# A transformer block on eight cores: shift and scale made in two blocks of 512 channels, and the token loads issued by ScalarE

## The chip, the cores and the metric

The kernel runs as one program on the 8 cores of one Trainium2 chip. Each core makes the output of its own 128 latent tokens and exchanges nothing with the others. The time is that of the device in microseconds (us), taken on the slowest core. Smaller is better. An engine runs its own list of instructions in order and waits on semaphores where the list says so. The engines are TensorE (PE in the profile, with its weight loads as PEld), VectorE (DVE), ScalarE (ACT), GpSimd (POOL) and SyncE (SP, here only a queue that issues transfers).

## The reference, cut to what matters

```python
silu_c, silu_cc = silu(c), silu(c_ctx)               # latent tokens use c, context tokens c_ctx
mod   = silu_c  @ ada_w + ada_b                      # 1024 -> 6 x 1024: sh1, s1, g1, sh2, s2, g2
mod_c = silu_cc @ ada_w + ada_b
h  = rmsnorm(x,   norm1_g) * (1 + s1)  + sh1
hc = rmsnorm(ctx, norm1_g) * (1 + cs1) + csh1
u_pool, q, k, v, gate_pool, gate_na = split(h @ w_in)
k_ctx, v_ctx = split(hc @ w_in[:, KV])
na   = neighbourhood_attention(rope(norm(q)), norm(q), rope(norm(k)), v, norm(k_ctx), v_ctx, rpb)
pool = pool_mixer(u_pool)
merged = sigmoid(gate_pool) * (pool @ w_branch_pool) + sigmoid(gate_na) * (na @ w_branch_na)
x = x + g1 * (merged @ w_out)
x = x + g2 * (relu(rmsnorm2(x) * (1 + s2) + sh2) @ w1) ** 2 @ w2
```

All of it is float32 and D is 1024. The first two of the six modulation vectors, the shift sh1 and the scale s1, are needed before any projection of h can begin.

## The kernel before, in words

A core holds T = 640 tokens: three blocks of 128 latent tokens (its own and its two neighbours') and 256 context tokens. They stand transposed in `xT`, as KD = 8 tiles of 128 channels by 640 tokens. Matmuls run on float32 values split into a high part (a cast to fp32r) and a low part (the rest), three matmuls for each product (`three`, L474 to L477). Weights come in 512 KB units of 128 x 1024 (`raw`). ScalarE casts the high part `w_hi` (L806) and VectorE subtracts for `w_lo` (L991). A ring of 8 slots holds units, more from the gates on. The order of units is K (`U_K`, 4), Q (4), V (4), pooling P (4), gates (16), then branches, output and MLP.

The modulation weights come in two kinds. `ada_t`, 16 tiles of 512 KB, gives shift and scale of the first norm. They are split as the units are (`t_high` on ScalarE at L822, `t_low` on VectorE at L1045) and multiplied on TensorE (`ada1`). In flight are 8 of them, and 4 high parts. `ada_r`, 32 tiles, gives the four other vectors. VectorE alone multiplies and sums these (`sum_to`, L1011 and L1005), with 4 in flight.

The head of the kernel is this. SyncE issues c, the first part of the constants, the 8 token tiles, and then `ada_t`. ScalarE squares the token tiles (L815) and VectorE adds them (L1035). TensorE sums over channels (L543). VectorE makes the inverse root and puts it on diagonals. TensorE spreads these over partitions (L550) and ScalarE copies the result to `rms_inv` (L829).

From there the work goes by channel tile k = 0 to 7, written out by hand on each engine. Two `ada_t` tiles give the shift and the scale of the 128 channels of k. VectorE copies that row out of PSUM (`copy_row`, L1039), TensorE turns it into columns (`turn_ada1`, L535), and VectorE adds the bias and makes the gain (`modulate`, L1065 and L1069). `normalise` (L1058) multiplies the tokens by `rms_inv`. ScalarE applies gain and shift (L835). VectorE casts `hi_h` (L1081) and subtracts `lo_h` (L1083), and TensorE adds tile k to the K projection of all five token blocks (15 matmuls, `narrow(U_K, ...)`). In its list TensorE turns the row of k + 1 and multiplies the `ada_t` tiles of k + 2 ahead of tile k. VectorE's list has, between these steps, the low parts of K's units and 11 sums of `ada_r` (`R_WITH_K`, `R_SUMMED`). SyncE's queue has the `ada_r` loads between the others, and each of these waits until VectorE has used its place.

After the K projection ScalarE squares the five K blocks (L846). VectorE first takes the low parts of the four Q units (`split_to(U_V)`), then makes head sums (L1102), an inverse root and `kz` (L1132). Only then come the low parts of the first V units, on which the V projection waits. TensorE does Q in between. The rest of VectorE's rotations follow (up to `q_ready`), and then sums and low parts in turn. The pooling projection, the attention by heads beside the gates, the output projection and the MLP come after that.

## Time and profile before

| | |
|---|---|
| runs | 352.33, 354.33, 360.17 us (median 354.33) |
| the profiled execution | 352.03 us, span of its slowest core (core 5) 350.3 us |
| spans of the other cores | 342.7 to 350.0 us |
| TensorE busy in the span | 309.1 us (88%) |
| VectorE busy | 275.8 us (79%) |
| ScalarE busy | 196.5 us (56%) |
| transfers | 90.35 MB, 258 GB/s in the mean |
| the chain that ended last | PE 56%, DVE 25%, DMA 11%, ACT 3% |

The busy share is a mean over stages. The chain of work that ended last names, at each moment, the engine whose work the end was waiting for. Times in the rows are us from the start of the span, those of core 5 throughout.

### The profile page before, as it was taken

How to read it: one execution, taken by the hardware profiler on the slowest of the kernel's cores; microseconds unless marked ns; L12 is line 12 of the kernel's file. 1: busy time of each engine (PE TensorE's matmuls, PEld its weight loads, DVE VectorE, ACT ScalarE, POOL GpSimd, SP SyncE). 2: the span in 40 equal slices, each digit the busy share in tenths (PEclk: the TensorE clock that was granted, in tenths of full speed). 3: DMA queues.
4: the chain of work that ended last, by engine and by line, in shares of the span. 5: the costliest groups of instructions: out<-in, count | busy, mean ns of one | idle time of the engine just before them, and what ended most of it. 6: DMA issues, size and time to landing. Idle time of an engine off the chain costs nothing.

```text
span 350.3 us, 3862 instructions; the slowest of 8 cores (342.7 to 350.3 us)
## 1 busy us (share of the span) xinstructions
PE 309.1 (88%) x1396; PEld 242.4 (69%) x1396; DVE 275.8 (79%) x393; ACT 196.5 (56%) x254; POOL 18.5 (5%) x32
## 2 busy tenths in 40 slices
PE   0189987997299999889999999999999999999995
PEld 0156765775188889867777886568788888887754
DVE  0678999979999835757667789885899977977882
ACT  3676644267306046156656586741978858767840
POOL 2000000000000000089100000000000000000000
PEclk9999999899778888868888888887689999999998
DMA  7999968699900698699999958819599999999911
GB/s 182 313 346 335 333 191 237 203 255 324 327 5 1 186 293 302 179 322 334 326 346 312 344 179 233 299 33 298 218 281 311 347 314 357 322 319 352 339 60 60
DMA packets 26230, 90.35 MB, mean 258 GB/s; under 512 B 3042, under 2 KB 4194, under 8 KB 26212
## 3 DMA queue, kind: packets, MB, share of 16 engines
q1 hardware_dynamic: 26212, 90.11, 80.4%
q8 instruction: 11, 0.18, 0.2%
q14 instruction: 7, 0.06, 0.0%
HBM read 89.58 MB, written 0.52 MB: 257 GB/s over the span
## 4 chain that ended last, share of the span: by engine, by line
PE 56%; DVE 25%; DMA 11%; ACT 3%; SPq 2%; issue 2%; DVEq 0%; ACTq 0%
PE ps L475 14%; PE ps L476 13%; PE ps L477 13%; DVE w_lo L991 9%; DMA raw<-in_units 8%; DVE acc L1011 4%; DMA ada_t<-in_ada_t 3%; PE ps L657 3%; PE ps L642 2%; DVE w_lo L1045 2%; DVE ada_lo L1045 2%; PE ps L650 2%; DVE xT L1058 1%; PE ps L739 1%; SPq L387 1%
## 5 line engine op out<-in xcount | busy, mean ns | idle before, releaser
L991 DVE TENSOR_TENSOR w_lo<-raw,w_hi 128x1024 fp32r<-128x1024 f32 x112 | 132.0, 1226 | 13.2 <-ACT w_hi L806 13.2
L806 ACT ACTIVATE w_hi<-raw 128x1024 fp32r<-128x1024 f32 x112 | 116.3, 1062 | 45.1 <-DMA raw<-in_units 44.4
L475 PE MATMUL ps<-w_hi,hi_h 128*128 128x512 f32 x88 | 38.2, 434 | 12.3 <-DVE w_lo L991 12.3
L1011 DVE SCALAR_TENSOR_TENSOR acc<-ada_r,c_silu,acc 128x1024 f32<-128x1024 f32 x30 | 38.4, 1279 | 3.8 <-DMA ada_r<-in_ada_r 2.9
L476 PE MATMUL ps<-w_hi,lo_h 128*128 128x512 f32 x88 | 37.2, 422 | 0.0
L477 PE MATMUL ps<-w_lo,hi_h 128*128 128x512 f32 x88 | 36.8, 418 | 0.0
L475 PEld LDWEIGHTS ps<-w_hi,hi_h 128*128 128x128 f32 x88 | 18.2, 207 | 18.3 <-DVE w_lo L991 13.8
L475 PE MATMUL ps<-w_hi,aT_hi 128*128 128x512 f32 x64 | 25.8, 403 | 1.7 <-DVE aT_lo L1301 1.0
L475 PE MATMUL ps<-w_hi,h_hi 128*128 128x512 f32 x64 | 26.9, 420 | 0.0
L477 PE MATMUL ps<-w_lo,h_hi 128*128 128x512 f32 x64 | 26.1, 408 | 0.0
L476 PE MATMUL ps<-w_hi,h_lo 128*128 128x512 f32 x64 | 26.1, 408 | 0.0
L476 PE MATMUL ps<-w_hi,aT_lo 128*128 128x512 f32 x64 | 25.0, 390 | 0.0
L477 PE MATMUL ps<-w_lo,aT_hi 128*128 128x512 f32 x64 | 25.0, 390 | 0.0
L835 ACT ACTIVATE xT<-xT,mod,gain 128x384 f32<-128x384 f32 (+1 forms) x16 | 9.7, 651 | 22.9 <-DVE gain L1069 22.9
L477 PEld LDWEIGHTS ps<-w_lo,hi_h 128*128 128x128 f32 x88 | 18.4, 209 | 4.0
L476 PEld LDWEIGHTS ps<-w_hi,lo_h 128*128 128x128 f32 x88 | 18.3, 208 | 3.5
L527 PE MATMUL ps<-w_hi,c_parts 128*4 128x256 f32 x64 | 18.2, 314 | 0.1
L543 PE MATMUL ps<-pack,xsum 128*128 128x1 f32 x10 | 2.3, 351 | 16.5 <-DVE xsum L1035 16.5
L475 PEld LDWEIGHTS ps<-w_hi,aT_hi 128*128 128x128 f32 x64 | 12.0, 188 | 6.8 <-DVE w_lo L991 2.7
L475 PE MATMUL ps<-w_hi,own_hi 128*128 128x512 f32 x32 | 15.7, 490 | 0.3 <-DVE w_lo L991 0.3
L475 PEld LDWEIGHTS ps<-w_hi,h_hi 128*128 128x128 f32 x64 | 12.9, 202 | 3.4 <-issue 0.9
L476 PEld LDWEIGHTS ps<-w_hi,h_lo 128*128 128x128 f32 x64 | 12.9, 201 | 2.8 <-issue 0.2
(188 smaller groups left out, 561.5 us busy)
## 6 DMA issues: line engine op xcount, KB each, us to landing
raw<-in_units SPq DMA_DIRECT2D x112, 512.0 KB, 9.5
ada_r<-in_ada_r SPq DMA_DIRECT2D x32, 512.0 KB, 10.2
ada_t<-in_ada_t SPq DMA_DIRECT2D x8, 512.0 KB, 11.3
raw<-in_ada_t SPq DMA_DIRECT2D x8, 512.0 KB, 11.7
xT<-in_xT SPq DMA_DIRECT2D x8, 320.0 KB, 8.0
bias<-in_bias SPq DMA_DIRECT2D x8, 192.0 KB, 7.9
pack<-in_pack SPq DMA_DIRECT2D x1, 771.0 KB, 13.9
xn<-in_x SPq DMA_DIRECT2D x1, 512.0 KB, 9.7
```

Source lines behind the costliest of these rows:

```text
L475: mm(o, xh, wh, start=first, stop=False)
L476: mm(o, xl, wh, start=False, stop=False)
L477: return mm(o, xh, wl, start=False, stop=last)
L527: mm(o, c, ada_hi[n % ADA_RING][:, w], start=(4 * half + e == 0), stop=False)
L642: mm(bank[2 * n][:, HALF - LAT:HALF], qrT[r, j, :], kT[r, j, 0:LAT], start=True, stop=True)
L650: last = nc.tensor.transpose(flat[:, 4 * HALF + t * P:4 * HALF + (t + 1) * P], prob[:, h % 2, t * P:(t + 1) * P], ident[:, :])
L657: last = mm(bank[2 * (h % 2) + 1][:, CTX:CTX + HD], probT[:, h % 2, t * P:(t + 1) * P], v[:, t, h * HD:(h + 1) * HD], start=(t == 0), stop ...
L806: fn(w_hi[s][:], raw[s][:], ACT.Copy).then_inc(hi_done, 1)
L835: fn(xT[:, k, x], xT[:, k, x], ACT.Identity, bias=mod1[:, k, c:c + 1], scale=gain1[:, k, c:c + 1]).then_inc(h_full, 1)
L991: TT(w_lo[s][:], raw[s][:], w_hi[s][:].bitcast(F32), ALU.subtract).then_inc(lo_done, 1)
L1011: ins = STT(out=acc[:, m, :], in0=src, scalar=c_silu[:, k, 0:1], in1=acc[:, m, :], op0=ALU.mult, op1=ALU.add)
L1045: TT(ada_lo[n % T_RING][:], ada_t[n % T_RING][:], ada_hi[n % ADA_RING][:].bitcast(F32), ALU.subtract)\
```

## The change

Shift and scale are no longer made tile by tile but in two blocks, of channels 0 to 511 and 512 to 1023. The `ada_t` tiles are laid out anew for it. Tile n of a block now holds 128 input channels by 512 shift and 512 scale channels, and 8 tiles make a block (4 channel tiles k). TensorE multiplies each with four matmuls of 512 columns in place of eight of 256. Block 0 is wholly multiplied, copied out (the shift row by VectorE, the scale row by ScalarE), turned (8 small matmuls) and made into gains before K's tile 0. The 8 tiles of block 1 are multiplied ahead of K's tiles 1, 2 and 3, and block 1 is turned ahead of tile 4.

The 8 token loads leave SyncE's queue and are issued by ScalarE ahead of all its other work, so that SyncE issues the first 8 `ada_t` tiles right after the constants. The cast `hi_h` goes from VectorE to ScalarE. Of the `ada_r` sums, 4 stay within K (11 before). The other 7 are spread behind it, and their loads in SyncE's queue with them.

The diff, cut to its core (without constants, declarations and the new place of `mod_row` in SBUF):

```diff
@@ SyncE
-        for n in range(KD):
-            sp.dma_start(xT[:, n, :], a["xT"][n]).then_inc(d_x[n], 16)
+        load_t(BLOCK_T)
+        load_unit(U_K)
+        load_t(4)
+        load_unit(U_K + 1)
+        load_t(4)
+        load_unit(U_K + 2)
+        load_unit(U_K + 3)
         sp.wait_ge(acc_zero, 2)
         sp.dma_start(acc[0:1, GATE1:GATE2 + 1:GATE2 - GATE1, :], a["ada_row"]).then_inc(d_row, 16)
-        load_t(2)
-        for k in range(1, KD):
-            load_t(2)
-            if k % 2:
-                load_unit(U_K + k // 2)
-            load_r(R_WITH_K[k])
+        load_r(4)
         sp.wait_ge(ada_t_used, ADA_T)
...
         load_r(2)
         for u in range(U_V + 2, U_GP):
             load_unit(u)
-            load_r(1)
-        load_r(R_EARLY - next_r)
+            load_r(2)
+        load_r(20 - next_r)
@@ TensorE
+        def ada1(n):
+            b, kk = n // BLOCK_T, n % BLOCK_T
+            if kk == 0 and b:
+                pe.wait_ge(shift_row, b)
+                pe.wait_ge(scale_row, b)
+            pe.wait_ge(t_lo_done, n + 1)
             for m in range(2):
+                o, w = bank[5 + b + m][0:4, :], slice(m * HALF, (m + 1) * HALF)
+                mm(o, c_parts[:, kk, :], ada_hi[n % ADA_RING][:, w], start=(kk == 0), stop=False)
+                last = mm(o, c_parts[:, kk, :], ada_lo[n % T_RING][:, w], start=False, stop=(kk == BLOCK_T - 1))
+            last.then_inc(ada_t_used, 1)
+
+        def turn_ada1(b):
+            pe.wait_ge(shift_row, b + 1)
+            pe.wait_ge(scale_row, b + 1)
+            for m in range(2):
+                for k in range(KB_HALF):
+                    c = 2 * (KB_HALF * m + k)
+                    last = mm(bank[5 + b][:, c:c + 2], mod_row[:, m, k * P:(k + 1) * P], sel[0:4, :], start=True, stop=True)
             last.then_inc(mod1_ps, 1)
...
-        ada1(0, (0,))
+        ada1(0)
+        ada1(1)
         for t in range(NT):
             pe.wait_ge(diag_ready, t + 1)
             last = mm(flat[:, t * P:(t + 1) * P], ones[:, :], diag[:, t, :], start=True, stop=True)
         last.then_inc(rb_ps, 1)
-        ada1(0, (1,))
+        for n in range(2, BLOCK_T):
+            ada1(n)
         turn_ada1(0)
-        ada1(1)
+        pe.wait_ge(ms_ready, 1)
 
         def before_k(k):
-            if k + 1 < KD:
-                turn_ada1(k + 1)
-            if k + 2 < KD:
-                ada1(k + 2)
+            for n in ((), (8, 9, 10), (11, 12, 13), (14, 15))[k] if k < 4 else ():
+                ada1(n)
+            if k == 4:
+                turn_ada1(1)
@@ ScalarE
+        for n in range(KD):
+            act.dma_start(xT[:, n, :], a["xT"][n]).then_inc(d_x[n], 16)
...
+        def scale_row_out(b):
+            act.wait_ge(ada_t_used, BLOCK_T * (b + 1))
+            if b:
+                act.wait_ge(mod1_ps, b)
+            fn(mod_row[:, 1, :], bank[6 + b][0:4, :], ACT.Copy).then_inc(scale_row, 1)
+
+        def hidden_in(k):
             act.wait_ge(xr_done, k + 1)
+            act.wait_ge(gain_ready, k // KB_HALF + 1)
             for x, c in SPANS:
                 fn(xT[:, k, x], xT[:, k, x], ACT.Identity, bias=mod1[:, k, c:c + 1],
                    scale=gain1[:, k, c:c + 1]).then_inc(h_full, 1)
+            act.wait_ge(h_full, 2 * k + 2)
+            fn(hi_h[:, k, :], xT[:, k, :], ACT.Copy).then_inc(h_hi_done, 1)
+
+        t_high(0, 2)
+        act.wait_ge(ms_ready, 1)
+        fn(rt[:, 0:NT], ms[:, 0:NT], ACT.Sqrt).then_inc(root_done, 1)
+        t_high(2, 4)
+        act.wait_ge(rb_ps, 1)
+        fn(rms_inv[:, :], flat[:, 0:T], ACT.Copy).then_inc(rb_copied, 1)
+        t_high(4, 8)
+        scale_row_out(0)
+        split_to(U_K + 1)
+        hidden_in(0)
+        t_high(8, 11)
+        hidden_in(1)
+        split_to(U_K + 2)
+        t_high(11, 14)
+        hidden_in(2)
+        t_high(14, 16)
+        hidden_in(3)
+        scale_row_out(1)
+        for k in range(4, KD):
             if k % 2 == 0:
                 split_to(U_K + k // 2 + 1)
-            if k + 3 < KD:
-                t_high(k + 3)
+            hidden_in(k)
@@ VectorE (its list for K before: see the loop at L1079)
+        def shift_row_out(b):
+            dve.wait_ge(ada_t_used, BLOCK_T * (b + 1))
+            if b:
+                dve.wait_ge(mod1_ps, b)
+            V.tensor_copy(mod_row[:, 0, :], bank[5 + b][0:4, :]).then_inc(shift_row, 1)
...
+        def modulate(b):
+            ks = slice(KB_HALF * b, KB_HALF * (b + 1))
+            dve.wait_ge(mod1_ps, b + 1)
+            for m in range(2):
+                c = 2 * KB_HALF * m
+                own.done(TT(by_block(mod1)[:, m, ks], bank[5 + b][:, c:c + 2 * KB_HALF].rearrange("p (k c) -> p k c", c=2),
+                            ada_b[:, 0:16].rearrange("p (m k) -> p m k", k=KD)[:, m, ks].unsqueeze(2)
+                            .to_broadcast([P, KB_HALF, 2]), ALU.add))
+            own.wait()
+            STT(out=gain1[:, ks, :], in0=by_block(mod1)[:, 1, ks], scalar=1.0,
+                in1=norm_g[:, 0, ks].unsqueeze(2).to_broadcast([P, KB_HALF, 2]), op0=ALU.add, op1=ALU.mult)\
+                .then_inc(gain_ready, 1)
+
+        def hidden_low(k):
+            dve.wait_ge(h_hi_done, k + 1)
+            TT(lo_h[:, k, :], xT[:, k, :], hi_h[:, k, :].bitcast(F32), ALU.subtract).then_inc(h_done, 1)
+
+        t_low(2, 6)
         dve.wait_ge(rb_copied, 1)
         normalise(0)
+        t_low(6, 8)
+        shift_row_out(0)
+        normalise(1)
+        normalise(2)
         modulate(0)
+        split_to(U_K + 1)
+        normalise(3)
+        t_low(8, 9)
+        hidden_low(0)
+        t_low(9, 11)
+        normalise(4)
+        hidden_low(1)
+        split_to(U_K + 2)
+        t_low(11, 14)
+        hidden_low(2)
+        normalise(5)
+        t_low(14, 16)
+        hidden_low(3)
+        shift_row_out(1)
+        normalise(6)
+        normalise(7)
+        modulate(1)
+        for k in range(4, KD):
             if k % 2 == 0:
                 split_to(U_K + k // 2 + 1)
+            hidden_low(k)
+            sum_to(k - 3)
         split_to(U_V)
...
+        sum_to(R_IN_K + 1)
         for t in range(NT):
             head_sums(t)
...
             if t:
                 split_to(U_V + 2 + t)
+                sum_to(R_IN_K + 2 + t)
...
-        sum_to(R_FIRST + 5)
-        split_to(U_P + 2)
-        sum_to(R_FIRST + 8)
-        split_to(U_GP)
+        for n in range(4):
+            sum_to(R_IN_K + 6 + 2 * n)
+            split_to(U_P + 1 + n)
+        sum_to(18)
```

## Rows read from the trace of the kernel before

**Rows 1.** Lines of VectorE, 31 to 82 us: xcount, busy us, mean ns, idle before.
```profile
L1011 DVE SCALAR_TENSOR_TENSOR acc<-ada_r,c_silu,acc 128x1024 f32<-128x1024 f32 x10 | 12.7, 1274 | 0.2
L1083 DVE TENSOR_TENSOR lo_h<-xT,hi_h 128x640 fp32r<-128x640 f32 x8 | 6.6, 826 | 0.3
L991 DVE TENSOR_TENSOR w_lo<-raw,w_hi 128x1024 fp32r<-128x1024 f32 x5 | 6.1, 1219 | 0.0
L1058 DVE TENSOR_TENSOR xT<-xT,rms_inv 128x640 f32<-128x640 f32 x7 | 5.7, 820 | 0.0
L1081 DVE CAST hi_h<-xT 128x640 fp32r<-128x640 f32 x8 | 3.8, 479 | 2.4 <-ACT xT L835 2.4
L1039 DVE COPY mod_row<-ps 4x256 f32<-4x256 f32 x7 | 2.8, 406 | 0.9 <-PE ps L528 0.9
```

**Rows 2.** Windows: stretch, its us, each engine's busy us (instructions), clock, DMA share, GB/s.
```profile
10.00:20.00 10.00, 3.40 (x16) 2.93 (x17) 7.34 (x9) 7.00 (x8) 0.00 (x0) 1.00 1.00 321
20.00:30.00 10.00, 8.46 (x39) 5.66 (x38) 7.90 (x20) 7.03 (x10) 0.00 (x0) 1.00 0.97 339
60.00:70.00 10.00, 8.43 (x39) 6.44 (x40) 9.90 (x16) 2.98 (x5) 0.00 (x0) 0.83 0.72 224
```

**Rows 3.** Timeline of ScalarE: start us, us, instruction, [idle before it <-releaser].
```profile
0.73 1.28 ACT L810 ACT_TABLE_LOAD   x1 [0.73 <-PEq L1414]
...
14.80 0.74 ACT L815 ACTIVATE xsq<-xT 128x640 f32<-128x640 f32 x1 [0.21 <-DMA xT<-in_xT]
16.40 1.06 ACT L822 ACTIVATE w_hi<-ada_t 128x1024 fp32r<-128x1024 f32 x1 [0.86 <-DMA ada_t<-in_ada_t]
24.31 0.70 ACT L829 ACTIVATE rms_inv<-ps 128x640 f32<-128x640 f32 x1 [1.51 <-PE ps L550]
69.86 1.21 ACT L835 ACTIVATE xT<-xT,mod,gain 128x384 f32<-128x384 f32 x2 [4.84 <-DVE gain L1069]
147.75 1.06 ACT L806 ACTIVATE w_hi<-raw 128x1024 fp32r<-128x1024 f32 x1 [7.96 <-DMA raw<-in_units]
```

**Rows 4.** Timeline of TensorE, its waits in the brackets.
```profile
16.54 2.27 PE L543 MATMUL ps<-pack,xsum 128*128 128x1 f32 x10 [16.54 <-DVE xsum L1035]
21.77 2.50 PE L550 MATMUL ps<-diag,pack 128*128 128x128 f32 x10 [1.04 <-DVE diag L1055]
26.48 1.01 PE L535 MATMUL ps<-pack,mod_row 4*128 4x2 f32 x4 [0.51 <-DVE mod_row L1039]
28.66 0.41 PE L527 MATMUL ps<-w_hi,c_parts 128*4 128x256 f32 x1
28.88 0.41 PE L528 MATMUL ps<-ada_lo,c_parts 128*4 128x256 f32 x1
...
72.70 0.60 PE L535 MATMUL ps<-pack,mod_row 4*128 4x2 f32 x4
77.33 0.50 PE L475 MATMUL ps<-w_hi,hi_h 128*128 128x512 f32 x1
80.64 0.39 PE L477 MATMUL ps<-w_lo,hi_h 128*128 128x512 f32 x1
95.59 0.79 PE L475 MATMUL ps<-w_hi,hi_h 128*128 128x512 f32 x1 [6.70 <-DVE w_lo L991]
130.58 0.40 PE L618 MATMUL ps<-hi_h,w_hi 128*128 128x256 f32 x1
```

**Rows 5.** Timeline of SyncE's queue: when each issue began.
```profile
1.63 4.80 SPq L387 DMA_DIRECT2D xT<-in_xT  x8
...
69.39 4.05 SPq L382 DMA_DIRECT2D raw<-in_units  x6
...
114.84 0.33 SPq L369 DMA_DIRECT2D ada_r<-in_ada_r  x1
```

**Rows 6.** Timeline of VectorE, behind the K projection.
```profile
81.84 4.62 DVE L991 TENSOR_TENSOR w_lo<-raw,w_hi 128x1024 fp32r<-128x1024 f32 x4
113.54 5.44 DVE L1011 SCALAR_TENSOR_TENSOR acc<-ada_r,c_silu,acc 128x1024 f32<-128x1024 f32 x4
```

More of the change, by code:

```diff
@@ L72 @@
 ADA_R = 4 * KD
-R_WITH_K = (0, 0, 1, 1, 1, 2, 2, 4)
-R_SUMMED = ((0, 1), (0, 2), (0, 3), (4, 5), (6, 7), (0, 7), (0, 7), (0, 7))
-R_FIRST = sum(R_WITH_K)
-R_EARLY, R_BEFORE_HEADS = 20, 24
+BLOCK_T = KD
+KB_HALF = KD // 2
+R_IN_K, R_BEFORE_HEADS = 4, 24
 F32 = mybir.dt.float32
@@ L815, in _, with t_high @@
             fn(xsq[:, k % 2, :] if k else xsum[:, :], xT[:, k, :], ACT.Square).then_inc(sq_done, 1)
-        def t_high(k):
-            for n in (2 * k, 2 * k + 1):
+        def t_high(first, last):
+            for n in range(first, last):
                 act.wait_ge(d_t[n % T_RING], 16 * (n // T_RING + 1))
@@ L1035, in _, with t_low @@
             TT(xsum[:, :], xsum[:, :], xsq[:, k % 2, :], ALU.add).then_inc(xsum_done, 1)
-        def copy_row(k):
-            dve.wait_ge(ada_t_used, 2 * (k + 1))
-            V.tensor_copy(mod_row[:, k % 2], bank[5 + k % 2][0:4, 0:2 * P].rearrange("p (m n) -> p m n", n=P))\
-                .then_inc(row_copied, 1)
-        def t_low(k):
-            for n in (2 * k, 2 * k + 1):
+        def shift_row_out(b):
[3 more added lines that the diff above has]
+            V.tensor_copy(mod_row[:, 0, :], bank[5 + b][0:4, :]).then_inc(shift_row, 1)
+        def t_low(first, last):
+            for n in range(first, last):
                 dve.wait_ge(t_hi_done, n + 1)
@@ L1046, in t_low @@
                     .then_inc(t_lo_done, 1)
-        t_low(0)
+        t_low(0, 2)
         dve.wait_ge(ssq_ps, 1)
```

66 lines of the change are left out of this document (8 added, 58 removed).

## The prediction

> **What bounds the kernel now.** I read the windows first. From 60 to 70 us VectorE is busy 9.90 of 10 us while ScalarE is busy 2.98 and TensorE 8.43 [rows 2]. So the K stage runs at VectorE's pace. The groups of its lines say with what: ten sums of ada_r cost 12.7 us, the cast hi_h 3.8, the row copies 2.8 [rows 1]. ScalarE shows the same from the other side. Ahead of a shift-and-scale it stood 4.84 us for VectorE's gain [rows 3]. Behind K the first V matmul stood 6.70 us for a low part of VectorE [rows 4]. Before the K stage the limit is another one. From 10 to 30 us the transfer engines are full (share 1.00 and 0.97, 321 and 339 GB/s) [rows 2], and the last token tile, number 8 in SyncE's queue, reached ScalarE at 14.80 us [rows 3]. The ada_t tiles stood behind the tokens, whose issues took until 6.43 us [rows 5], and the first was cast at 16.40 [rows 3].
>
> **A mark for the sum.** The first V matmul at 95.59 us [rows 4] closes the part that the change rewrites. I work out where it moves and let all behind it move along. S is the time at which the last token tile has landed. Before, S is 14.8 and the mark lies at S + 80.8.
>
> **VectorE's relief.** Within K it loses 7 sums (7 x 1.27 = 8.9 us), 8 casts (3.8 us) and most of the 8 row copies (two of twice the width stay, some 1.2 of 3.3 us) [rows 1]. That is 15 us off the engine that set the pace. The stage does not win 15, as the next limits are close. I follow them in three pieces.
>
> **Piece 1, from S to K's first matmul.** On top of S: square 0.74 [rows 3] and addition, so that TensorE starts at 1.7 (16.54 less 14.80) and its sums take 2.27 [rows 4], to 4.0. Two ada_t tiles follow in TensorE's list, ahead of the spreading (one before). A 256-column matmul came each 0.22 us (28.66, 28.88) [rows 4], so a tile is 1.7 us at that pace. At K's pace, where 512 columns take 0.24 (15 matmuls from 77.33 to 80.64, 0.236 apart) [rows 4], it is 0.9. The spreading took 2.50 [rows 4], or half at the faster pace. rms_inv (0.70) is then out at 9.0 to 10.6. ScalarE's list holds the last four casts of block 0 behind it: 4 x 1.05 [rows 3], to 13.2 to 14.8. VectorE's subtractions (1.22 each as L991, same shape [rows 1]) pair with them and with one normalise, and the last tile's matmuls end at 16.4, or at 20.2 if TensorE stays slow. Row copies: 0.41 is for 256 columns [rows 1], so 0.6 for 512, on two engines at once. Turning: two column matmuls took 0.60, and 1.01 at the slow pace [rows 4], so eight take 2.4 to 4.0. Gains: three small operations, 0.6. Shift and scale 1.21 and the cast 0.74 [rows 3] on ScalarE. Then both lists put ada_t tile 8 ahead of hidden_low(0): 1.05 and 1.22. With hidden_low at 0.83 [rows 1] K begins at S + 25.1 (all fast) to S + 30.5 (all slow). I take 25.8, near the fast end, because TensorE now works unbroken from 1.7 to 8; the 95.59 start shows 0.79 for a matmul that later takes 0.39 [rows 4], so it does speed up when kept busy.
>
> **Piece 2, K.** TensorE needs 3.5 us for one k (15 matmuls, [rows 4]). Eight k are 28.0, eight ada_t tiles between them 7.2, turning block 1 2.4. VectorE needs about 13 us up to hidden_low(3) and TensorE 17 up to k = 3, so TensorE now leads. One new wait is built in: block 1 is turned right ahead of tile 4, and tile 4 needs its gain (0.6), shift and scale (1.21), cast (0.74) and low part (0.83): 3.4 us in which TensorE stands. Sum 41.0 us. Queued behind that standing matmul is all of K's rest, and VectorE's four sums lie beside it at no cost.
>
> **Piece 3, from K's end to the mark.** Before: 95.59 less 81.0 = 14.6 us, of which 4.6 are four low parts for Q ahead of the head sums [rows 6]. Q's loads waited for the last ada_t tile until 69.4 us [rows 5]. Now they go out some 22 us ahead of K's end, so these four low parts fall into K. What is left is 9.9 us.
>
> **The mark after** is S + 25.8 + 41.0 + 9.9 = S + 76.7, 4.1 us less than before from the same S. At this point the sum goes by S alone.
>
> **S, the queue that the tokens leave.** Before, constants and tokens (2.62 MB) had the engines for themselves. After, SyncE issues 8 ada_t tiles (4.19 MB) in the same microseconds. The engines are full [rows 2], so whatever ada_t gets there is taken from the tokens. No row shows two queues at once. The bounds: ada_t takes nothing, and S is 14.8 less the 0.9 us by which ScalarE can start earlier (it began at 0.73 [rows 3], the token issues at 1.63 [rows 5]), 13.9. If its table load of 1.28 stays ahead of them, they start 0.4 later than before instead. Or the two queues go transfer for transfer, and the eighth token tile lands with the eighth ada_t tile: 4.19 MB at 339 GB/s [rows 2] are 12.4 us more, S = 26.2 to 27.1. I take 26.2. In rows, the full share is the nearest thing, and it speaks for taking turns. The cost is not made good by ada_t being there early, as ScalarE's list has all eight squares ahead of the first cast.
>
> The Trainium skill says in "DMA: Bandwidth & Descriptors", section on queues, rings and completion order, that each engine "round-robins between the queue rows it has work for", and that issuing from several engines only saves issue time. By that rule the tokens are late, as in the far bound; without it the near bound would hold, and no run here shows it yet.
>
> **Sum.** 26.2 + 76.7 = 102.9, 7.3 us later than 95.59. Behind the mark, VectorE has 3 sums more (3.8 us) before q_ready, which was at 113.5 [rows 6], and TensorE asks for it at 130.6 [rows 4]: hidden, and 3.8 us at most if that cover of 17 us were gone. SyncE's queue is held there by the sums (ada_r at 114.84 [rows 5]), and the gate unit that ScalarE waited 7.96 us for came at 147.75 [rows 3]. From q_ready to that unit 17 transfers of 0.52 MB stand in place of 15, 27 us at 321 GB/s [rows 2], against 33 between 114.84 and 147.75. I put this at nothing, with 3 us to either side. 352.0 + 7.3 is 359.3 in the terms of the profiled execution, which is 2.3 under the median of the runs. I say 359.
>
> **Rivals.**
> - **The tokens keep their bandwidth** (chance 0.21; this one ends on the other side). Place: the transfer engines from 2 to 15 us. Price: S = 13.9 and the mark at 90.6, 5.0 us earlier, 347. It decides from S under 18.9 on. For it: the token loads lead ScalarE's list and are issued first. Against: the engines are full.
> - **Bytes are shared evenly** (0.19). S is 14.8 + 2.62 MB at 339 GB/s (7.7) less 0.5, about 22. The mark is at 98.7, 3.1 later, 355.
> - **TensorE stays slow in piece 1** (0.12). The gaps of VectorE's pairs (1.22 a tile against 0.9) keep it at the pace of 28.66, and 4.7 us come on top, 364. For it: those rows lie in a like stretch.
> - **The change doesn't free VectorE** (in the 0.48 of the forecast, as it would look alike): ScalarE's 8 us of casts make it the one that K waits for. Its K work by my count is 15.5 us up to tile 3 against TensorE's 17.
>
> **How the numbers follow.** Forecast 0.48, the others 0.21, 0.19 and 0.12. The range reaches from 346.5, the fast rival with a little downstream gain, to 365, which holds the slow head; each end leaves out about 1 in 10. Two per cent, about what a measurement of this kernel can tell from no change, is 7 us, and my forecast lies just there. Slower by more: half of the forecast and the cold rival, and a little of the even sharing, 0.39. Faster by more needs the fast rival and 2 us beyond it, 0.14 with what I may have missed. Within: 0.47.
>
> **What would show it.** The last square on ScalarE at 26 to 27 us (22 or 14 for the rivals) decides S. K's first matmul lies 25 to 27 us behind it. There is one wait of some 3.4 us on TensorE ahead of tile 4, K lasts 41 us, and 10 us lie between K's end and the first V matmul. A wait of K's other tiles for ScalarE's cast, or a shift of the mark that the end does not share, would prove me wrong.

## The result and the profile after

The changed kernel took 379.77 us (median of 4 runs, 377.39 to 382.02) against 353.93 us for the kernel before. The ratio is 1.076, with a 95% interval of 1.072 to 1.081. It is 26 us slower where 5 us were forecast, outside the range. The profiled execution took 382.02 us. Ratios, here and below, are of the runs in which neither die ran slow, while medians are of all runs, so the two need not agree.

The spans of the cores with their mean granted TensorE clock, two of the eight:

```profile
core 4: 380.0 us, clock 0.828
core 6: 360.6 us, clock 0.881
```

The first thing to see is the clock. Six of the eight cores have 0.827 to 0.836 here, where the kernel before had 0.887 to 0.927. The core with the highest clock is also the one that ends 19 us ahead of the slowest. So two questions have to be kept apart: how much the list of work got longer, and how much the clock took. The experiments come to both.

The head of core 4, ScalarE's timeline (start us, us, instruction, the idle time before it and who ended it). It answers to [rows 3, 5]:

```profile
0.73 4.60 ACTq L812 DMA_DIRECT2D xT<-in_xT  x8
...
24.42 0.74 ACT L819 ACTIVATE xsq<-xT 128x640 f32<-128x640 f32 x1 [1.25 <-DMA xT<-in_xT]
...
75.38 1.20 ACT L838 ACTIVATE xT<-xT,mod,gain 128x384 f32<-128x384 f32 x2 [4.30 <-DVE gain L1097]
...
94.95 1.58 ACT L870 ACTIVATE sq<-ps 128x512 f32<-128x512 f32 x3 [6.33 <-PE ps L475]
```

The token loads are issued first, from 0.73 us, and land last: the eighth is squared at 24.42 in place of 14.80, although it is 2.62 MB in all that is waited for. ScalarE stood between all the later squares for a transfer. The last row gives K's end, 94.95.

TensorE's timeline, which answers to [rows 4]:

```profile
26.16 2.27 PE L542 MATMUL ps<-pack,xsum 128*128 128x1 f32 x10 [26.16 <-DVE xsum L1059]
42.52 1.94 PE L535 MATMUL ps<-pack,mod_row 4*128 4x2 f32 x16 [0.77 <-DVE mod_row L1065]
50.08 0.77 PE L473 MATMUL ps<-w_hi,hi_h 128*128 128x512 f32 x1 [5.62 <-DVE lo_h L1103]
50.65 0.63 PE L474 MATMUL ps<-w_hi,lo_h 128*128 128x512 f32 x1
51.07 0.63 PE L475 MATMUL ps<-w_lo,hi_h 128*128 128x512 f32 x1
...
53.74 0.40 PE L473 MATMUL ps<-w_hi,hi_h 128*128 128x512 f32 x1
53.97 0.39 PE L474 MATMUL ps<-w_hi,lo_h 128*128 128x512 f32 x1
...
72.86 1.94 PE L535 MATMUL ps<-pack,mod_row 4*128 4x2 f32 x16
78.35 0.77 PE L473 MATMUL ps<-w_hi,hi_h 128*128 128x512 f32 x1 [3.54 <-DVE lo_h L1103]
78.92 0.63 PE L474 MATMUL ps<-w_hi,lo_h 128*128 128x512 f32 x1
79.34 0.63 PE L475 MATMUL ps<-w_lo,hi_h 128*128 128x512 f32 x1
...
84.03 0.42 PE L474 MATMUL ps<-w_hi,lo_h 128*128 128x512 f32 x1
84.29 0.39 PE L475 MATMUL ps<-w_lo,hi_h 128*128 128x512 f32 x1
...
104.79 0.79 PE L473 MATMUL ps<-w_hi,hi_h 128*128 128x512 f32 x1 [4.44 <-DVE w_lo L1015]
...
172.75 1.66 PE L644 MATMUL ps<-kT,qrT 64*128 64x384 f32 x4 [11.67 <-ACT up L916]
```

From these rows the loss falls into three parts. The mark of the prediction, the first V matmul, moved from 95.59 to 104.79 (9.2 us). From there to the first scores it took 68.0 us in place of 54.6: they were at 150.15 before, as this row of the kernel before says.

```profile
150.15 1.51 PE L642 MATMUL ps<-kT,qrT 64*128 64x384 f32 x4 [2.28 <-ACT up L892]
```

That is 13.4 us. From the first scores to the end it is 207.2 us in place of 200.1, 7.1 more. 9.2 + 13.4 + 7.1 = 29.7, the difference of the spans (380.0 less 350.3). The last part is not a longer list: the clock there was 0.79 in place of 0.87, and in a later profile of the same changed kernel, at 0.96, these stages took 198.7 us. The kernel before, with the clock in the third place from the end:

```profile
150.00:350.00 200.00, 192.25 (x822) 149.04 (x822) 156.89 (x208) 127.83 (x162) 15.66 (x26) 0.87 0.84 274
```

VectorE's groups of lines in K, from 50 to 95 us, which answer to [rows 1]:

```profile
L1015 DVE TENSOR_TENSOR w_lo<-raw,w_hi 128x1024 fp32r<-128x1024 f32 x7 | 8.3, 1221 | 0.0
L1035 DVE SCALAR_TENSOR_TENSOR acc<-ada_r,c_silu,acc 128x1024 f32<-128x1024 f32 x5 | 6.4, 1282 | 0.0
L1065 DVE COPY mod_row<-ps 4x512 f32<-4x512 f32 x1 | 0.7, 679 | 3.3 <-PE ps L525 3.3
```

VectorE was relieved as meant: 5 sums in place of 10, no casts, one row copy. It is busy 31.4 of these 45 us (41.4 for TensorE), and part of its idle time is spent waiting for TensorE now, as the last of these lines shows.

Behind the mark, VectorE's list from `q_ready` on:

```profile
126.51 0.75 DVE L1029 TENSOR_SCALAR acc<-ada_r,c_silu 128x1024 f32<-128x1024 f32 x1
...
128.56 1.22 DVE L1015 TENSOR_TENSOR w_lo<-raw,w_hi 128x1024 fp32r<-128x1024 f32 x1
...
138.38 1.23 DVE L1015 TENSOR_TENSOR w_lo<-raw,w_hi 128x1024 fp32r<-128x1024 f32 x1 [6.01 <-ACT w_hi L808]
...
144.09 1.23 DVE L1015 TENSOR_TENSOR w_lo<-raw,w_hi 128x1024 fp32r<-128x1024 f32 x1 [1.90 <-ACT w_hi L808]
...
149.08 1.23 DVE L1015 TENSOR_TENSOR w_lo<-raw,w_hi 128x1024 fp32r<-128x1024 f32 x1 [1.17 <-ACT w_hi L808]
...
157.87 1.23 DVE L1015 TENSOR_TENSOR w_lo<-raw,w_hi 128x1024 fp32r<-128x1024 f32 x1 [5.51 <-ACT w_hi L808]
```

And SyncE's queue (start of each issue, and how long the queue stood at it):

```profile
95.32 16.73 SPq L367 DMA_DIRECT2D ada_r<-in_ada_r  x2
112.09 0.43 SPq L380 DMA_DIRECT2D raw<-in_units  x1
...
140.83 7.43 SPq L367 DMA_DIRECT2D ada_r<-in_ada_r  x4
...
162.08 0.43 SPq L380 DMA_DIRECT2D raw<-in_units  x1
```

Each `ada_r` load waits for a sum, and the units stand behind these loads. From 95 to 112 us the queue stood for the sixth sum, between the rotations. The third gate unit, issued at 141.07 before, went out at 162.08. ScalarE has that unit's cast ahead of the copies of u, and TensorE's 11.67 us ahead of the scores are the wait for these copies.

### The profile page after: what moved, and what is told of

The parts are those of the page before. It is cut to its first block, busy times and chain, and to the rows that moved or that the text cites. A ratio compares the mean times of both kernels' runs of the same rounds, so it can differ in the third digit from the quotient of the medians.

```text
span 380.0 us, 3720 instructions; the slowest of 8 cores (360.6 to 380.0 us)
## 1 busy us (share of the span) xinstructions
PE 317.3 (83%) x1332; PEld 249.7 (66%) x1332; DVE 269.7 (71%) x369; ACT 200.1 (53%) x264; POOL 17.3 (5%) x32
## 3 DMA queue, kind: packets, MB, share of 16 engines
q10 hardware_dynamic: 1152, 2.62, 2.2%
## 4 chain that ended last, share of the span: by engine, by line
PE 67%; DVE 15%; DMA 10%; ACT 3%; issue 2%; ACTq 1%; SPq 0%; DVEq 0%
PE ps L473 18%; PE ps L474 17%; PE ps L475 17%; DVE w_lo L1015 6%; DMA xT<-in_xT 5%; DMA raw<-in_units 4%; DVE acc L1035 3%; PE ps L659 2%; PE ps L644 2%; PE ps L524 2%; PE ps L525 2%; PE ps L652 1%; PE ps L741 1%; PE ps L775 1%; PE ps L645 1%
## 5 line engine op out<-in xcount | busy, mean ns | idle before, releaser
L808 ACT ACTIVATE w_hi<-raw 128x1024 fp32r<-128x1024 f32 x112 | 114.0, 1058 | 46.5 <-DMA raw<-in_units 46.3
L473 PEld LDWEIGHTS ps<-w_hi,hi_h 128*128 128x128 f32 x88 | 19.1, 217 | 20.7 <-issue 9.3
L473 PE MATMUL ps<-w_hi,h_hi 128*128 128x512 f32 x64 | 28.9, 452 | 0.0
L474 PE MATMUL ps<-w_hi,h_lo 128*128 128x512 f32 x64 | 28.1, 440 | 0.0
L475 PE MATMUL ps<-w_lo,h_hi 128*128 128x512 f32 x64 | 28.0, 437 | 0.0
L473 PE MATMUL ps<-w_hi,aT_hi 128*128 128x512 f32 x64 | 27.8, 435 | 0.0
L474 PE MATMUL ps<-w_hi,aT_lo 128*128 128x512 f32 x64 | 27.8, 434 | 0.0
L475 PE MATMUL ps<-w_lo,aT_hi 128*128 128x512 f32 x64 | 27.7, 433 | 0.0
L542 PE MATMUL ps<-pack,xsum 128*128 128x1 f32 x10 | 2.3, 351 | 26.2 <-DVE xsum L1059 26.2
L542 PEld LDWEIGHTS ps<-pack,xsum 128*128 128x128 f32 x10 | 2.2, 329 | 26.1 <-issue 26.1
L644 PE MATMUL ps<-kT,qrT 64*128 64x384 f32 x16 | 8.1, 696 | 11.7 <-ACT up L916 11.7
L473 PE MATMUL ps<-w_hi,own_hi 128*128 128x512 f32 x32 | 15.8, 494 | 1.4 <-DVE w_lo L1015 1.4
L475 PEld LDWEIGHTS ps<-w_lo,h_hi 128*128 128x128 f32 x64 | 14.3, 223 | 2.9
```

Of the source, the lines that this page charges most:

```text
L473: mm(o, xh, wh, start=first, stop=False)
L474: mm(o, xl, wh, start=False, stop=False)
L475: return mm(o, xh, wl, start=False, stop=last)
L542: last = mm(bank[7][:, t:t + 1], xsum[:, t * P:(t + 1) * P], ones[:, 0:1], start=True, stop=True)
L644: mm(bank[2 * n][:, HALF - LAT:HALF], qrT[r, j, :], kT[r, j, 0:LAT], start=True, stop=True)
L808: fn(w_hi[s][:], raw[s][:], ACT.Copy).then_inc(hi_done, 1)
```

## The experiments

All landmarks, from the slowest core of each profile unless said. The kernels were run in four sets behind the result. The kernel before ran in each, with medians of 355.9, 352.7, 353.1 and 359.9 us. Ratios are to it, on the same chip and in the same set; times of different sets should be compared by ratio only.

| kernel | last square | first K | first V | first scores | V to scores | time (median) | ratio (95%) |
|---|---|---|---|---|---|---|---|
| before | 14.8 | 33.9 | 95.6 | 150.2 | 54.6 | 353.9 | 1 |
| before, core 0 (clock 0.925) | 15.3 | 33.1 | 94.7 | 145.9 | 51.2 | | |
| changed, the result | 24.4 | 50.1 | 104.8 | 172.8 | 68.0 | 379.8 | 1.076 (1.072 to 1.081) |
| changed, second set | 24.9 | 51.4 | 106.5 | 167.8 | 61.3 | 368.0 | 1.042 (1.037 to 1.048) |
| changed, third set | 25.3 | 50.1 | 105.0 | 166.7 | 61.7 | 371.0 | |
| changed, fourth set | 24.5 | 49.4 | 105.6 | 171.7 | 66.1 | 379.8 | 1.056 (1.053 to 1.060) |
| sums first | 25.2 | 50.1 | 105.0 | 165.4 | 60.4 | 367.5 | 1.035 (1.029 to 1.041) |
| tokens by SyncE | 15.5 | 41.3 | 96.0 | 158.3 | 62.3 | 362.4 | 1.019 (1.015 to 1.023) |
| tokens by ScalarE alone | 14.5 | 44.1 | 98.6 | 160.6 | 62.0 | 361.1 | 1.019 (1.006 to 1.031) |
| both | 14.7 | 40.7 | 95.7 | 154.5 | 58.8 | 359.2 | 1.012 (1.007 to 1.018) |
| and 11 sums in K | 15.8 | 41.8 | 104.5 | 155.0 | 50.5 | 353.5 | 1.003 (1.000 to 1.006) |
| and block 1 turned ahead of tile 3 | 13.4 | 41.1 | 101.1 | 151.6 | 50.5 | 353.0 | 0.999 (0.993 to 1.005) |
| changed, cast on VectorE | 26.5 | 52.8 | 107.1 | 171.1 | 64.0 | 379.1 | 1.055 (1.051 to 1.059) |
| before, tokens by ScalarE | 22.5 | 39.1 | 100.8 | 152.9 | 52.1 | 357.8 | 1.001 (0.994 to 1.008) |
| before, sums in turn | 13.9 | 34.1 | 95.7 | 152.0 | 56.3 | 353.0 | 1.004 (0.995 to 1.013) |
| before, sums behind | 15.0 | 32.5 | 91.6 | 153.0 | 61.4 | 353.8 | 1.001 (0.997 to 1.005) |
| before, cast on ScalarE | 13.1 | 33.6 | 93.1 | 144.7 | 51.6 | 348.9 | 0.968 (0.954 to 0.982) |
| the same, again | 14.7 | 32.5 | 92.0 | 143.1 | 51.1 | 352.4 | 0.979 (0.975 to 0.982) |

My first theory after the result had two separate causes, the tokens' share of the transfer engines and the order of sums and low parts on VectorE. Four kernels tested it in the first set, in which the changed kernel itself did not run.

**The sums first.**

```diff
-        for n in range(4):
-            sum_to(R_IN_K + 6 + 2 * n)
-            split_to(U_P + 1 + n)
-        sum_to(18)
+        sum_to(16)
+        split_to(U_P + 2)
+        sum_to(19)
+        split_to(U_GP)
```

> The changed kernel with one edit on VectorE: behind q_ready it does sums to 16, then the low parts of two P units, sums to 19, and the rest of the low parts, as the kernel before did, in place of two sums and one low part in turn. Theory (list order): in the changed kernel the sums stand behind low parts whose casts ScalarE makes only behind its copies of the turned keys, and SyncE's later units stand behind those sums; so from the first V matmul to the first scores it took 68.0 us against 54.6 before. With the sums first I expect 57 to 60 there, TensorE's wait of 11.7 us for the copies of u cut to 4 or less, and 9 to 11 us off the time (from 380 to about 370). Rival (bytes): 17 transfers in place of 15 behind q_ready fill the transfer engines whatever the order; then 65 or more stay, and at most 3 us come off. Rival (clock): the whole loss behind the mark is TensorE at the granted clock of 0.81; then the stage stays at 66 or more too.

The time was 367.45 us, which looks like the expected 370. But it is not the order that did it. The changed kernel, unaltered, came to 368.04 in the next set, and by ratio the edit brought 1.042 to 1.035, with intervals that overlap. From the first V matmul to the first scores it took 60.4 us against 61.3. TensorE's wait for the copies of u did shrink, from 10.7 to 4.8 us, as the row shows, yet the scores start only 0.9 us sooner behind the mark. So the wait at this place is not what makes the stage long. The theory of list order falls as the explanation of the large loss.

```profile
165.40 1.02 PE L644 MATMUL ps<-kT,qrT 64*128 64x384 f32 x2 [4.78 <-ACT up L916]
```

**The tokens back in SyncE's queue**, ahead of the `ada_t` tiles:

```diff
# SyncE, ahead of load_t(BLOCK_T)
+        for n in range(KD):
+            sp.dma_start(xT[:, n, :], a["xT"][n]).then_inc(d_x[n], 16)
# ScalarE
-        for n in range(KD):
-            act.dma_start(xT[:, n, :], a["xT"][n]).then_inc(d_x[n], 16)
```

> The changed kernel with the 8 token loads back in SyncE's queue, ahead of the ada_t tiles. Theory (shared bandwidth): the last token tile lands near 15 us in place of 24.4, all of the head follows it, K's first matmul comes at 40.5 in place of 50.1, the first V matmul at 95 in place of 104.8, and 9 to 10 us come off the time (380 to 370). Rival (the head is bound by ada_t): the eighth ada_t tile can land no earlier than the same 7 MB take, about 26 us, and its cast, low part and product set K's start; then K starts at 45 or later and 5 us or less come off.

The last square is at 15.45 (TensorE's first V matmul at 96.01), K's first matmul at 41.28 and not at 40.5. Every landmark up to the mark moved by 8.8 to 9 us together, and 2.3% came off by ratio, 8 us. The theory holds. The rival does not: with `ada_t` queued behind the tokens K starts 25.8 us after the last square, and with `ada_t` beside them 25.7.

```profile
15.45 0.74 ACT L819 ACTIVATE xsq<-xT 128x640 f32<-128x640 f32 x1 [0.18 <-DVE xsum L1059]
```

```profile
96.01 0.80 PE L475 MATMUL ps<-w_hi,hi_h 128*128 128x512 f32 x1 [4.44 <-DVE w_lo L1015]
```

**Both edits.**

> Both edits, the sums first and the tokens back in SyncE's queue; what is left of the change is the two blocks, the cast on ScalarE, and fewer sums in K. If the two losses are separate they add up: 19 to 21 us off, about 359, still above the kernel before (353 to 354) because of the wait at tile 4. Rival (clock): with K done earlier and closer packed, TensorE's clock falls to 0.81 as early as in the changed kernel and stays there, and 362 to 366 remain.

359.21 us, ratio 1.012. The edits add up (0.7% more than the tokens alone, where the sums alone brought 0.7%, both within their intervals), but what they add up to is less than the first result asked for, since part of that was clock.

**The kernel before, its tokens issued by ScalarE**, and nothing else:

> The kernel before, with only the token loads moved to ScalarE's list. Theory (shared bandwidth): the last token tile lands at 22 to 25 us in place of 14.8, the first V matmul comes 7 to 9 us later (103 to 105), and the time is 361 to 363. Rival (what the tokens lose, the ada_t tiles win): K's stage is at VectorE's pace, which finds its ada_t tiles ready sooner; then the mark moves by 3 us or less and the time stays within 3 us of the kernel before.

The tokens are as late as expected (22.54), the first V matmul is 5.2 us later (100.75), and the ratio does not show it: 1.001, interval 0.994 to 1.008. But the clocks were not alike. The runs behind the ratio had means of 0.93 to 0.96 with the edit and 0.89 to 0.94 without. In these runs the cores with a clock of 0.95 to 0.97 took 347.7 us in the mean against 343.9, and those with 0.87 to 0.90 took 355.0 against 351.6. So at a like clock the edit costs some 3.5 us, between the theory and its rival, where the same edit is worth 8 us in the changed kernel. Part of the reason for the difference is in the rows. From the last square to K's first matmul the old head needs 19.1 us with the tokens in front, and 16.6 us here, because the `ada_t` tiles are in already; in the new head it is 25.7 and 25.8, whatever comes first. Where the other 1.7 of the 5.2 us went behind the mark these runs do not settle.

```profile
22.54 0.74 ACT L815 ACTIVATE xsq<-xT 128x640 f32<-128x640 f32 x1 [1.83 <-DMA xT<-in_xT]
```

```profile
100.75 0.79 PE L473 MATMUL ps<-w_hi,hi_h 128*128 128x512 f32 x1 [6.69 <-DVE w_lo L991]
```

The clocks of the four profiles of that set were 0.92 to 0.97, so the changed kernel was run again with the next.

> The changed kernel, unaltered, on the same chip as the kernels beside it. The four kernels run so far, on another run of the chip, had a mean granted clock of 0.93 to 0.97, where the changed kernel had 0.83. Theory (its own waits): its time stays at 377 to 382 wherever it runs. Rival (clock): its loss is in part a clock that the chip happened to grant then; with 0.93 or more it comes in at 368 to 373, and the stage from the first V matmul to the first scores at 64 us or less in place of 68.0.

368.04 us, at a clock of 0.94 in all four runs. The rival holds: some 12 us of the first result went with the clock. A slower clock stretches TensorE's own stages, and it does more. ScalarE has the casts of the P units behind its copies of the turned keys, and these come when TensorE has turned them. At 0.96 (105 to 150 us) VectorE stood 2.12 us for the first of these casts, where at 0.79 it stood 6.01:

```profile
105.00:150.00 45.00, 41.77 (x220) 36.13 (x221) 38.39 (x64) 13.63 (x22) 0.00 (x0) 0.96 0.59 183
```

```profile
136.18 1.23 DVE L1015 TENSOR_TENSOR w_lo<-raw,w_hi 128x1024 fp32r<-128x1024 f32 x1 [2.12 <-ACT w_hi L808]
```

The same window of the changed kernel in the result, and its stages from the scores on:

```profile
105.00:150.00 45.00, 43.23 (x191) 36.77 (x192) 34.45 (x60) 13.77 (x22) 0.00 (x0) 0.79 0.51 164
...
173.00:380.00 207.00, 201.25 (x822) 160.28 (x821) 156.67 (x207) 126.47 (x161) 14.16 (x24) 0.79 0.82 262
```

The kernel before shows the size on two cores of one execution: 54.6 us from V to scores on core 5 at 0.81 and 51.2 on core 0 at 0.96. At a high clock the changed kernel is 10.1 us longer in this stage (61.3 at 0.92 against 51.2), at a low one 13.4 (68.0 at 0.77 against 54.6).

**The kernel before with sums and low parts in turn.**

```diff
-        sum_to(R_FIRST + 5)
-        split_to(U_P + 2)
-        sum_to(R_FIRST + 8)
-        split_to(U_GP)
+        for n in range(4):
+            sum_to(R_FIRST + 2 + 2 * n)
+            split_to(U_P + 1 + n)
```

> The kernel before, with one edit on VectorE: behind q_ready the 8 sums and 4 low parts come two sums and one low part in turn, as the change has it, in place of 5 sums, 2 low parts, 3 sums, 2 low parts. Nothing else differs. Theory (list order): low parts wait for casts behind ScalarE's key copies, the later sums and SyncE's loads behind them; the unit that ScalarE waits for ahead of the copies of u lands later, and the time is 3 to 6 us longer. Rival (the number of sums left behind q_ready is what costs, not their order): within 1 us of the kernel before.

353.03 us, ratio 1.004 with an interval of 0.9% to either side, 1.7 us in the stage. At like clocks the two kernels agree: cores at 0.95 to 0.97 took 342.2 us in the mean against 342.3, cores at 0.87 to 0.90 348.5 against 348.0. The rival holds. With 8 sums behind `q_ready` the order is worth next to nothing.

**11 sums in K again**, on top of both edits:

```diff
-        load_r(2)
+        load_r(7)
         for u in range(U_V + 2, U_GP):
             load_unit(u)
-            load_r(2)
+            load_r(1)
...
-            sum_to(k - 3)
+            sum_to(2 * (k - 3))
         split_to(U_V)
+        sum_to(11)
...
-        sum_to(R_IN_K + 1)
...
-                sum_to(R_IN_K + 2 + t)
```

> Tokens back in SyncE's queue and sums first (as the kernel that had both edits, 359.2), and also 11 sums within K again and the loads of ada_r behind it as in the kernel before. What is left of the change: two blocks, the cast on ScalarE, no sums before tile 4. Theory: K is at TensorE's pace (VectorE was busy 31 of 45 us there), so the 7 sums fit into it at no cost, and the stage from the first V matmul to the first scores falls from 58.8 to 54 to 56: 3 to 4 us off, 355 to 356. Rival: the sums push the low parts of Q behind K's end and the first V matmul comes 3 us or more later, so that nothing is won.

The stage fell from 58.8 to 50.5 us, to what the kernel before needs at this clock. This names the cause of the 10 us: the number of sums and of `ada_r` loads left behind the mark (the edit moves both, and does not part them). But the rival was right beside it. The sums push VectorE's way to the first V matmul out by 8.8 us, to 104.5, so that the scores start where they did (155.0 against 154.5). By ratio 1.0% came off all the same. That gain lies behind the scores (196.5 us to the end at a clock of 0.96, against 201.3 at 0.94). How much of it is the clock, and what the rest is, these runs do not show.

**The kernel before with its sums behind K**, as the change has them, is the same test from the other side. The sums follow K's tiles as the change has them, and what follows K is the change's. Not shown are the table of sums by tile, two `ada_r` loads for each unit in place of one, and the sums ahead of the head sums and between the rotations.

```diff
-R_WITH_K = (0, 0, 1, 1, 1, 2, 2, 4)
+R_WITH_K = (0, 0, 1, 0, 1, 0, 1, 1)
...
-        sum_to(R_FIRST + 5)
-        split_to(U_P + 2)
-        sum_to(R_FIRST + 8)
-        split_to(U_GP)
+        for n in range(4):
+            sum_to(R_FIRST + 6 + 2 * n)
+            split_to(U_P + 1 + n)
+        sum_to(18)
```

> The kernel before with only its ada_r sums moved as the change moves them: 4 in K, one ahead of the head sums, 3 between the rotations, two and one low part in turn behind q_ready, and two ada_r loads for each unit in SyncE's queue. Theory (sums put off): K gets 6 to 9 us shorter, since VectorE paces it, but the stage from the first V matmul to the first scores gets longer than 54.6 by about as much, 61 to 64, since the units behind q_ready wait for 16 sums and 16 loads; the time stays within 2 us of the kernel before. Rival (sums put off are free, as VectorE has gaps there): the stage stays at 55 to 57 and 5 us or more come off the time.

K's part got shorter as expected (Q was through 9.4 us sooner), the first V matmul came 4.0 us sooner, the stage took 61.4 us, and the time is 1.001 of the kernel before. The theory holds and the rival is out. The scores start 2.8 us later (153.0 against 150.2), and the clock hides it in the ratio: the runs with the edit had means of 0.95, those without 0.89 to 0.91.

```profile
91.62 0.79 PE L475 MATMUL ps<-w_hi,hi_h 128*128 128x512 f32 x1 [12.13 <-DVE w_lo L991]
...
153.00 1.66 PE L642 MATMUL ps<-kT,qrT 64*128 64x384 f32 x4 [10.69 <-ACT up L892]
```

**Block 1 turned ahead of tile 3**, on top of the kernel with 11 sums in K:

```diff
-            for n in ((), (8, 9, 10), (11, 12, 13), (14, 15))[k] if k < 4 else ():
+            for n in ((), (8, 9, 10), (11, 12, 13, 14, 15))[k] if k < 3 else ():
                 ada1(n)
-            if k == 4:
+            if k == 3:
                 turn_ada1(1)
```

> The kernel with 11 sums in K, with one more edit on TensorE: the last two ada_t tiles are multiplied ahead of K's tile 2 and block 1 is turned ahead of tile 3 in place of tile 4, so that gain, scale, cast and low part of tile 4 are made while TensorE works on tile 3. Theory (the built-in wait): TensorE stood 3.5 us ahead of tile 4 and then ran some 3.4 us of matmuls at half pace, which costs 1.6 more; both go, and the time is 4 to 5 us under the kernel without this edit, 350 to 352, under the kernel before. Rival: the wait moves to the first tiles (tile 2 must wait for five products whose casts ScalarE has not made), and 2 us or less come off.

0.999 against 1.003, some 1 us, with intervals of 0.6% and 0.3% to either side. The time fits the rival, but neither the theory nor the place that the rival names is right. The wait moved on to a late tile of K, where VectorE has 11 sums in its list again:

```profile
73.91 0.47 PE L475 MATMUL ps<-w_hi,hi_h 128*128 128x512 f32 x1 [0.74 <-DVE lo_h L1103]
81.43 0.50 PE L475 MATMUL ps<-w_hi,hi_h 128*128 128x512 f32 x1 [3.84 <-DVE lo_h L1103]
```

The third set asked whether it is the issuer or the sharing that delays the tokens, and which single part of the change is worth having.

**Tokens by ScalarE, with nothing beside them.** SyncE waits for the eighth:

```diff
+        for n in range(KD):
+            sp.wait_ge(d_x[n], 16)
         load_t(BLOCK_T)
```

> The changed kernel with the token loads still issued by ScalarE, but SyncE waits until all eight have landed before it issues the first ada_t tile. Nobody shares the transfer engines with the tokens now, and the issuer is the one of the change. Theory (shared bandwidth, not the issuer, delays the tokens): the last token tile lands at 13 to 15 us in place of 24.4 to 25.2, and the first V matmul comes near that of the kernel with the tokens in SyncE's queue (96.0), at 96 to 99, as the ada_t tiles now start 2 us late. Rival (issue by ScalarE is slow in itself): the last tile lands at 18 us or later.

```profile
0.73 4.89 ACTq L814 DMA_DIRECT2D xT<-in_xT  x8
...
14.52 0.74 ACT L821 ACTIVATE xsq<-xT 128x640 f32<-128x640 f32 x1 [0.19 <-DVE xsum L1061]
```

The last square is at 14.52, from the same issuer and with the same start at 0.73 as the 24.42 of the changed kernel. It is the sharing. K starts 29.6 us behind it in place of 25.8, as the `ada_t` tiles now start late, and the first V matmul is at 98.6, in the expected band.

**The cast on ScalarE alone**, in the kernel before:

```diff
# ScalarE, behind the two scalings of tile k
+            act.wait_ge(h_full, 2 * k + 2)
+            fn(hi_h[:, k, :], xT[:, k, :], ACT.Copy).then_inc(h_hi_done, 1)
# VectorE
-            dve.wait_ge(h_full, 2 * k + 2)
-            V.tensor_copy(hi_h[:, k, :], xT[:, k, :]).then_inc(h_hi_done, 1)
```

> The kernel before with only the cast hi_h moved to ScalarE. Theory (VectorE paces K): 8 casts of 0.48 us leave its list in K, the first V matmul comes 3 to 4 us earlier (92), and 3 us come off the time. Rival (a new hand-over): ScalarE's cast lies between scale and low part, 0.3 us longer than VectorE's own and behind a wait; in the two tiles where VectorE already waited for the scale the gain is lost, and 1 us or less comes off.

> The kernel before with only the cast hi_h on ScalarE, once more and with more rounds, as its first set had many disturbed runs. Theory (VectorE paces K, 3.8 us of casts leave it): 3 to 4 us under the kernel before, ratio 0.988 to 0.992. Rival (a larger gain, 0.968 as in the first set, since later stages keep more than the 2.5 us by which the first V matmul moved).

348.90 us against 353.13 (ratio 0.968, interval 0.954 to 0.982), and in the fourth set 352.39 against 359.86 (0.979, interval 0.975 to 0.982). It was faster than both kernels in both sets. The second ratio lies between the theory's 0.988 to 0.992 and the rival's 0.968. But the first V matmul moved by 2.5 to 3.6 us only, and most of what goes beyond that is clock. The first ratio rests on two runs of this kernel, at 0.97, against four of the kernel before at 0.89 to 0.91. In the fourth set the runs of this kernel had 0.91 and those of the kernel before 0.84 to 0.89. There the cores with a clock of 0.89 to 0.905 took 349.2 us in the mean against 348.3, and those with 0.905 to 0.93 took 344.8 against 347.8. So at a like clock the cast is worth 3 us at most, in line with the landmark, and it can be less. Whether the edit itself brings the higher clock these runs do not show.

```profile
93.06 0.79 PE L475 MATMUL ps<-w_hi,hi_h 128*128 128x512 f32 x1 [5.08 <-DVE w_lo L993]
...
144.68 1.66 PE L642 MATMUL ps<-kT,qrT 64*128 64x384 f32 x4 [4.24 <-ACT up L894]
```

**The changed kernel with the cast back on VectorE.**

```diff
# ScalarE
-            act.wait_ge(h_full, 2 * k + 2)
-            fn(hi_h[:, k, :], xT[:, k, :], ACT.Copy).then_inc(h_hi_done, 1)
# VectorE
+            dve.wait_ge(h_full, 2 * k + 2)
+            V.tensor_copy(hi_h[:, k, :], xT[:, k, :]).then_inc(h_hi_done, 1)
```

> The changed kernel with the cast hi_h back on VectorE. Theory (in the changed kernel TensorE and the hand-overs pace K, not VectorE): the cast on VectorE is 0.48 us against 0.74 on ScalarE, K's first tile and tile 4 come 0.3 us earlier and VectorE's later work has room, so the time stays within 1.5 us of the changed kernel. Rival (VectorE is still the pace): K gets 3 us longer or more.

379.06 us against 379.82 in the same set. The theory holds: the part that pays in the kernel before pays nothing in the changed one, where TensorE's waits in K are the two hand-overs at tiles 0 and 4.

**The changed kernel twice more.**

> The changed kernel once more, unaltered, on the chip of this call. It had a granted clock of 0.83 in its first runs (380) and 0.94 in the second (368), against 0.89 to 0.95 for the kernel before in both. If the clock belongs to the chip and the moment, this third set can lie at either, and its ratio to the kernel before follows it: 1.04 at 0.94, 1.07 at 0.83. If the waits of the kernel were all, the ratio would be the same in all three sets.

> The changed kernel, unaltered, a fourth time. If its clock of 0.83 in the first set was of that chip and moment, this set lies at 0.93 to 0.95 and 366 to 370 like the second, 1.04 of the kernel before; if the kernel draws the low clock by itself, about half of the sets lie near 380.

The third set has no ratio. Its six runs took 366.2 to 385.7 us, and the two in which every core had a clock of 0.92 or more took 366.2 and 368.3. The fourth was at 0.82 to 0.83 again with 379.82 us, on the chip that had granted 0.94 in the second. Of the two forecasts for it the second fits: of its four sets, the result among them, two were at the low clock. But the kernel before was lower in that set as well (0.84 to 0.89, 359.86 us, where the second set had 0.91 to 0.95 and 352.69). So the level goes with the moment, on one and the same chip, and when it is low the changed kernel gets still less of it than the kernel before. Why it gets less is open.

What the list of work costs by itself can be read from cores at nearly like clocks. In the second set the changed kernel's four cores at 0.95 took 358.0 us in the mean and the kernel before's at 0.96 took 343.5; in the fourth it was 373.4 at 0.83 against 356.5 at 0.85. That is 14 to 17 us, some 4%, at either level, and the rest of the 26 us of the result went with the clock.

## Why the prediction was wrong

The head was right in mechanism and in most numbers.

- **S.** Forecast 26.2, measured 24.4. The term was 1.8 us too large. All three cases of S were stated, and the evenly alternating one is the nearest, with the even sharing of bytes (22) 2.4 us away on the other side. Six profiles of this head gave 24.4 to 26.5, so the runs show that the engines are shared, but not by which of the two rules. By the rule cited from the Trainium skill ("DMA: Bandwidth & Descriptors", queues, rings and completion order) the tokens had to come late; the trace agrees, with 24.42 beside `ada_t` and 14.52 from the same queue without it.
- **Piece 1.** Forecast 25.8 behind S, measured 25.7.
- **Piece 2.** Forecast 41.0, measured 44.9 (50.08 to 94.95). The built-in wait was there at its size (3.54 against 3.4). Missing was what a stop costs afterwards. At 50.08 and at 78.35, behind 5.6 and 3.5 us of idling, matmuls came 0.43 us apart, the lower of TensorE's two levels (1.2 GHz), for 3.4 and 5.7 us, before they came 0.23 apart at the upper one. That is some 1.6 us the first time and 2.7 the second, which accounts for the excess of 3.9, and the prediction cites such a slow start at 95.59 [rows 4] without counting it here.
- **Piece 3.** Forecast 9.9, measured 9.8 (94.95 to 104.79).
- **The mark.** Forecast 7.3 us later, measured 9.2.

**The step that failed** is "Behind the mark ... I put this at nothing, with 3 us to either side". It was 10.1 us at a high clock and 13.4 at a low one. The sums before `q_ready` had the right size: it moved from 17.9 to 21.7 us behind the mark, the 3.8 forecast. But they were called hidden, because TensorE asks for `q_ready` late, and they are not: all that stands behind them in VectorE's list, and the loads that wait for it, start later by as much. For the stretch behind `q_ready` I compared bytes, 17 transfers at the full rate against 15 at the rate seen, and took the lower bound as the time. The transfer engines are not what paces it: their share was 0.61 in the stage (0.55 before). From `q_ready` to the issue of the third gate unit it took 35.6 us in place of 27.5. VectorE begins 13 sums there in place of 10 (the expectation of the kernel with its sums behind K counts 16, which is the number from the mark on), its low parts wait 14.6 us for ScalarE's casts in place of 7.8, and SyncE's loads wait for the sums one by one. VectorE's low parts in this stretch, before (113.54 to 141.07 us) and after (126.51 to 162.08):

```profile
L991 DVE TENSOR_TENSOR w_lo<-raw,w_hi 128x1024 fp32r<-128x1024 f32 x5 | 6.0, 1222 | 7.8 <-ACT w_hi L806 7.8
L1015 DVE TENSOR_TENSOR w_lo<-raw,w_hi 128x1024 fp32r<-128x1024 f32 x5 | 6.1, 1225 | 14.6 <-ACT w_hi L808 14.6
```

At a high clock (second set, against core 0 of the kernel before) the stretch took 30.0 us in place of 24.5. With the 3.8 us before it that is 9.3 of the stage's 10.1. The experiments show that it is the number of sums left behind and not their order: 58.8 to 50.5 us with 11 sums back in K, and 51.2 (core 0) to 61.4 in the kernel before with its sums moved out, but 61.3 to 60.4 with the order alone. They also show the other half: the sums cost in K about what they save behind it, as the scores started at 155.0 and 154.5 with and without them there. The prediction named a shift of the mark that the end does not share as a sign of being wrong, and it came: 9.2 us at the mark, 29.7 at the end. "VectorE's relief" was entered as won in K and as free behind it, and a deferred sum is not free there.

**A second miss** is the clock. The sum was made at the clock of the profiled execution and the range held nothing for another. A mean clock of 0.83 in place of 0.94, about an eighth less, went with 12 us between two sets of the same kernel. At the clock of the second set the result is 368.0, 15.3 us above the kernel before and 3 above the range's end, so the prediction would have missed there too: 359 and the 10.1 us of the failed step are outside the range by themselves.

Of the rivals, the fast one is out (the tokens do not keep their bandwidth), and TensorE's slow pace held in piece 1 only for its first two `ada_t` tiles (the turn took 1.94 us, under the 2.4 of the fast case). The last rival asked whether ScalarE would pace K. It did not: TensorE stood once within K, for the hand-over at tile 4, of which ScalarE's scaling and cast are a part.

In all, of the 4.2% at the high clock, the shared transfer engines are 2.3%, the sums and their order about 1.6%, and the wait at tile 4 some 0.4%. These are differences of ratios, each with an interval of 0.3% to 0.6% to either side, and partly of different sets. What is left without them is a kernel level with the one before. The two blocks were not run by themselves, so what they cost or win is not shown.

## What to carry to other kernels

A load that all else waits for should have the transfer engines for itself: when they are full, issuing it from a second queue gives it a share, not a lead, and here the loads first in line landed 10 us later. Work taken off the engine that paces a stage must be priced again where it is put down, with the queue behind it: count the instructions and the waits between there and the next thing that someone waits for, not the bytes. And before large changes are combined, run their parts alone: the one that paid here, by up to 3 us at a like clock, was hidden in a combination that lost. When two kernels are granted different clocks, compare cores at like clocks before a ratio is believed: it moved two readings here, the late tokens in the kernel before (3.5 us, where the ratio said nothing) and the cast (up to 3 us, where the ratios said 7 to 11).
